# Mixture-of-experts stage: the gathers of further expert pairs moved ahead of their own group, and the four closing products signalling one by one

## What was changed

The two further pairs that come first (those outside the loop over quads) no longer gather anything, and neither do the pairs of a quad between their own steps. In place of that each quad begins with `before_quad`: TensorE gathers its four banks of tokens in one go, and ScalarE and VectorE take them, ahead of the quad's own first pair. The down products of further pairs no longer wait for the copies of gathered banks. The second part of the change is at the end of a layer: each of the four closing products raises `y_done` by one, and VectorE waits for the bank that it is about to read instead of for all four. SyncE's waits on `y_done` stay at 1.

```diff
--- before.py
+++ after.py
@@ -1146,7 +1146,7 @@
                 if not isinstance(v, int) or v > 0:
                     eng.wait_ge(s, v)
 
-            def each_pair(eng, main, tail, total, no_tail=None, after_four=None):
+            def each_pair(eng, main, tail, total, no_tail=None, after_four=None, before_quad=None):
 
                 half = MAIN_PAIRS // 2
                 for n in range(4):
@@ -1170,6 +1170,8 @@
                     with eng.Fori(0, TAIL_STEPS // 2) as i:
                         for k in (1, 2):
                             with eng.If(more > i * 8 + 4 * k):
+                                if before_quad:
+                                    before_quad(i * 4 + (MAIN_PAIRS + 2 * k), k % 2)
                                 for u in range(2):
                                     tail(i * 4 + (MAIN_PAIRS + 2 * k + u), u, k % 2, i * 2 + (half + k))
 
@@ -1267,14 +1269,14 @@
                         act.copy(xgT[0][:, 2 * part:2 * part + 2, :], banks[part][:, :].rearrange("p (k s) -> p k s", k=2)
                                  ).then_inc(xg_act, 1)
 
-                    def take(n, u, v):
+                    def take(n, u, v, turned_pairs=0):
 
                         act.wait_ge(ga_done, n * 2 + 5)
-                        wait(act, gu_done, n)
+                        wait(act, gu_done, n + turned_pairs)
                         act.copy(xgT[1 - v][:, 4 * u:4 * u + 2, :], banks[6][:, :].rearrange("p (k s) -> p k s", k=2)
                                  ).then_inc(xg_act, 1)
 
-                    def pair(n, u, v, m):
+                    def pair(n, u, v, m, further=False):
                         act.wait_ge(gu_done, n + 1)
                         wait(act, u_ready, n)
                         act.activation(SG, banks[4][:, 0:FF], ACT.Silu).then_inc(silu_done, 1)
@@ -1282,7 +1284,8 @@
 
                             act.wait_ge(ssd_done, 1)
                             act.dma_start(gbias, ada_b[l, 5 * D:6 * D].partition_broadcast(P)).then_inc(gate_in, 16)
-                        take(n, u, v)
+                        if not further:
+                            take(n, u, v)
                         wait(act, sc_done, n)
                         act.wait_ge(pT_ready, n + 1)
                         for h in range(2):
@@ -1294,9 +1297,14 @@
                         if n is None:
                             act.wait_ge(table_ready, 1)
                         else:
-                            pair(n, u, v, m)
-
-                    each_pair(act, pair, tail, total_blocks)
+                            pair(n, u, v, m, further=True)
+
+                    def gathered(n, v):
+
+                        for u in range(2):
+                            take(n - 2 + u, u, 1 - v, turned_pairs=1 - u)
+
+                    each_pair(act, pair, tail, total_blocks, before_quad=gathered)
                     if l == 0:
                         act.wait_ge(mid_summed, 1)
                         act.copy(mid_row, banks[5][:, :]).then_inc(row_copied, 1)
@@ -1387,10 +1395,10 @@
                                           gate_parts[:, v, :, :, 0].bitcast(F32), ALU.subtract
                                           ).then_inc(pick_ready, 1)
 
-                    def take(n, u, v):
+                    def take(n, u, v, turned_pairs=0):
 
                         dve.wait_ge(ga_done, n * 2 + 6)
-                        wait(dve, gu_done, n)
+                        wait(dve, gu_done, n + turned_pairs)
                         dve.tensor_copy(xgT[1 - v][:, 4 * u + 2:4 * u + 4, :],
                                         banks[7][:, :].rearrange("p (k s) -> p k s", k=2)).then_inc(xg_dve, 1)
 
@@ -1491,11 +1500,17 @@
                             dve.scalar_tensor_tensor(mid_acc, mid_unit, mid_one, mid_acc, ALU.mult, ALU.add
                                                      ).then_inc(mid_added, 1)
 
-                    each_pair(dve, pair, tail, total_blocks, after_four=add_unit if l == 0 else None)
-
-                    dve.wait_ge(y_done, 1)
+                    def gathered(n, v):
+
+                        for u in range(2):
+                            take(n - 2 + u, u, 1 - v, turned_pairs=1 - u)
+
+                    each_pair(dve, pair, tail, total_blocks, after_four=add_unit if l == 0 else None,
+                              before_quad=gathered)
+
                     for t in range(TT):
                         for h in range(2):
+                            dve.wait_ge(y_done, 2 * t + h + 1)
                             cols = slice(512 * h, 512 * h + 512)
                             tmp = reused[:, 512 * (2 * t + h):512 * (2 * t + h + 1)]
                             dve.tensor_tensor(tmp, banks[2 * t + h][:, :], gate_bc[:, cols], ALU.mult
@@ -1517,6 +1532,11 @@
                     def gather(m, v, part, bank):
 
                         pe.wait_ge(pick_ready, m + 1)
+                        gather_quad(None, v, part, bank)
+
+                    def gather_quad(n, v, part, bank):
+                        if n is not None and part == 0:
+                            pe.wait_ge(o_lo, n * 2)
                         for k in range(2):
                             kk = 2 * part + k
                             for t in range(TT):
@@ -1663,7 +1683,8 @@
                                              gate_parts[:, v, t, 2 * u:2 * u + 2, :].rearrange("p b a -> p (b a)"),
                                              start=(t == 0), stop=(t == 1))
                         last.then_inc(pt_done, 1)
-                        gather(m + 1, 1 - v, 2 * u, banks[6])
+                        if not in_tail:
+                            gather(m + 1, 1 - v, 2 * u, banks[6])
                         pe.wait_ge(u_ready, n + 1)
                         pe.wait_ge(pT_ready, n + 1)
                         for j in range(2):
@@ -1671,7 +1692,8 @@
                         last.then_inc(uT_done, 1)
                         if isinstance(n, int) and n == 0:
                             first_blocks()
-                        gather(m + 1, 1 - v, 2 * u + 1, banks[7])
+                        if not in_tail:
+                            gather(m + 1, 1 - v, 2 * u + 1, banks[7])
                         if isinstance(n, int) and n == 0:
                             block_table()
                         if isinstance(n, int) and n < 2:
@@ -1682,7 +1704,8 @@
                         pe.wait_ge(uT_ready, n + 1)
                         for h in range(2):
 
-                            pe.wait_ge(xg_dve if h else xg_act, n + 3)
+                            if not in_tail:
+                                pe.wait_ge(xg_dve if h else xg_act, n + 3)
                             for j in range(2):
                                 for b in range(2):
                                     last = pe.matmul(banks[6 + h][64 * b:64 * b + 64, :], UT[:, j, 64 * b:64 * b + 64],
@@ -1695,13 +1718,23 @@
                         if n is not None:
                             pair(n, u, v, m, in_tail=True)
 
-                    each_pair(pe, pair, tail, total_blocks, lambda: scatter(MAIN_PAIRS))
+                    def gathered(n, v):
+
+                        for u in range(2):
+                            if u:
+
+                                pe.wait_ge(xg_act, n + 1)
+                                pe.wait_ge(xg_dve, n + 1)
+                            for h in range(2):
+                                gather_quad(n, v, 2 * u + h, banks[6 + h])
+
+                    each_pair(pe, pair, tail, total_blocks, lambda: scatter(MAIN_PAIRS), before_quad=gathered)
 
                     pe.wait_ge(pgb_ready, 1)
                     for b in range(4):
                         last = pe.matmul(banks[b][:, :], zeros[:, :], pick[:, 0].rearrange("p t s -> p (t s)"),
                                          start=False, stop=True, skip_group_check=True)
-                    last.then_inc(y_done, 1)
+                        last.then_inc(y_done, 1)
                     if l == 0:
                         pe.wait_ge(mid_added, KC)
                         for q in range(4):
```

## The program it belongs to

```python
for l in range(DEPTH):
    ...
    x = x + g1 * mix
    h = rms_norm(x, norm2_w[l]) * (1 + sc2) + sh2
    x = x + g2 * moe_ffn(h, ...)

def moe_ffn(h, ...):
    ...
    def expert_block(y, blk):
        tok, g, e = blk
        xb = h_pad[tok]
        u = jax.nn.silu(xb @ w_gate[e]) * (xb @ w_up[e])
        out = u @ w_down[e]
        return y.at[tok].add(out * g[:, None].astype(out.dtype)), None
    ...
    shared = (jax.nn.silu(hf @ ws_gate) * (hf @ ws_up)) @ ws_down
    return (y[:T] + shared).reshape(B, S, D)
```

## Baseline

| | |
|---|---|
| time, median of 3 runs | 1464.92 us (1462.37 to 1465.65) |
| profiled execution | 1463.54 us, its span 1461.4 us |
| mean granted TensorE clock | 0.979 |
| TensorE matmul busy | 1390.7 us (95%) |
| VectorE busy, ScalarE busy | 545.2 us (37%), 280.0 us (19%) |
| gather matmuls, L1524 | 1120, 166.8 us busy |
| output splits, L1472 | 132 |
| gate loads from DMA | 132 |

### One profiled run, no edit

The page is one execution under the profiler, slowest core; times in us unless marked ns, Lnnn a source line. Parts: engine busy times, 40 slices in busy tenths (PEclk is TensorE's granted clock), DMA queues, the critical chain, the costliest instruction groups (busy, mean ns, idle before and its releaser), DMA issues. The chain is left out here.

```text
span 1461.4 us, 18699 instructions
## 1 busy us (share of the span) xinstructions
PE 1390.7 (95%) x6796; PEld 723.8 (50%) x6796; DVE 545.2 (37%) x1245; ACT 280.0 (19%) x556; POOL 34.9 (2%) x44
## 2 busy tenths in 40 slices
PE   4999989999999999999969988999999999999996
PEld 1445445544445444454448854554544545445453
DVE  1367262333333333333334973432232322323223
ACT  1036221111111111111130531111111111111111
POOL 3020000000000000000010000000000000000000
PEclk9899999999999999999979999999999999999998
DMA  9969864999999999999970416689999999999990
GB/s 353 365 243 341 345 285 185 401 421 421 422 422 422 422 422 422 422 422 422 424 299 34 173 58 258 264 331 411 413 419 406 419 411 409 418 413 408 418 410 31
DMA packets 84409, 510.93 MB, mean 350 GB/s; under 512 B 19054, under 2 KB 21149, under 8 KB 25737
## 3 DMA queue, kind: packets, MB, share of 16 engines
q1 hardware_dynamic: 80441, 507.81, 85.7%
q10 hardware_dynamic: 3552, 2.24, 0.5%
q0 software_dynamic: 368, 0.25, 0.1%
HBM read 507.20 MB, written 3.06 MB: 349 GB/s over the span
## 5 line engine op out<-in xcount | busy, mean ns | idle before, releaser
L1650 PE MATMUL bank<-ring,W 128*64 128x512 f32 x1088 | 239.4, 592 | 2.3 <-DVE W L1414 0.9
L1688 PE MATMUL bank<-ring,W 128*64 128x512 f32 x1056 | 241.1, 598 | 0.0
L1650 PE MATMUL bank<-ring,hT 128*64 128x512 f32 x1024 | 225.2, 592 | 0.0
L1472 DVE SCALAR_TENSOR_TENSOR split<-bank,W,split 128x512 fp32r<-128x512 f32 x132 | 99.1, 751 | 190.2 <-ACT split L1290 185.6
L1446 DVE TENSOR_TENSOR W<-W,bank 128x256 f32<-128x256 f32 x66 | 40.9, 619 | 337.5 <-ACT W L1280 337.5
L1524 PE MATMUL bank<-pick,split 128*128 128x256 f32 x1120 | 166.8, 292 | 0.0
L1650 PEld LDWEIGHTS bank<-ring,W 128*64 128x64 f32 x1088 | 79.5, 137 | 155.9 <-issue 155.9
L1650 PEld LDWEIGHTS bank<-ring,hT 128*64 128x64 f32 x1024 | 73.6, 137 | 146.2 <-issue 146.2
L1629 PE MATMUL bank<-split,pickT 128*128 128x512 f32 x528 | 140.5, 408 | 3.3 <-DVE split L1472 3.3
L1524 PEld LDWEIGHTS bank<-pick,split 128*128 128x128 f32 x1120 | 142.3, 190 | 1.0 <-issue 1.0
L1290 ACT ACTIVATE split<-bank,W 128x512 fp32r<-128x512 f32 x132 | 90.7, 687 | 244.0 <-PE bank L1688 244.0
(11 more groups left out here) (266 smaller groups left out, 1043.6 us busy)
## 6 DMA issues: line engine op xcount, KB each, us to landing
ring<-in_exp_w_gate SPq DMA_DIRECT2D x132, 1024.0 KB, 11.0
ring<-in_exp_w_up SPq DMA_DIRECT2D x132, 1024.0 KB, 13.0
ring<-in_exp_w_down SPq DMA_DIRECT2D x132, 1024.0 KB, 11.2
ring<-in_ada_w SPq DMA_DIRECT2D x40, 1024.0 KB, 7.1
W<-in_ada_w SPq DMA_DIRECT2D x8, 1024.0 KB, 16.6
ring<-in_pw_w SPq DMA_DIRECT2D x4, 2048.0 KB, 13.9
ring<-in_w_in SPq DMA_DIRECT2D x4, 1952.0 KB, 12.3
ring<-in_w_out SPq DMA_DIRECT2D x1, 4096.0 KB, 16.0
```

Of the source, the lines that this page charges most:

```text
L1472: dve.scalar_tensor_tensor(O_lo[:, cols], banks[6 + h][:, :], gslot[:, 0:1], O_hi[:, cols].bitcast(F32), ALU.mult, ALU.subtract).then_inc( ...
L1650: last = pe.matmul(banks[4][64 * b:64 * b + 64, :], xgT[v][:, k, c0:c0 + 64], gu(slot(2 * u + b), k), start=(k == 0), stop=(k == KC - 1))
L1688: last = pe.matmul(banks[6 + h][64 * b:64 * b + 64, :], UT[:, j, 64 * b:64 * b + 64], down(slot(2 * u + b), j, h), start=(j == 0), stop=(j ...
```

## Expected

TensorE, 95% busy, was taken to bound the 64 main pairs, whose order stays. Further pairs 0.6, layer 1's close 0.8 and layer 0's close 1.4 us sum to 2.8 us: 1462.1 us, between 1459.5 and 1465.3.

## Timing with the edit

The edit hardly moved the run time (-0.29%).

| | before | changed |
|---|---|---|
| time, median of 22 runs | 1464.91 us | 1460.84 us |
| ratio of the times, 95% interval | 1 | 0.9971 [0.9961, 0.9981] |
| span of the profiled execution | 1461.4 us | 1458.2 us |
| TensorE's branch at L1168, layer 0 and layer 1 | 4.70, 4.77 us | 5.03, 3.32 us |

A forecast was written before the change was run, and what follows sets the result against it.

The forecast's parts named there:

- that lean: Whole kernel: chance 0.47 for a time within 0.2%, 0.44 for faster by over 0.2%, 0.09 for slower.
- the forecast 0.19%: Whole kernel: faster by 2.8 us, or 0.19%, to 1462.1 us.
- 1.4 + 0.8: Layer closes: VectorE starts after one product, not four; about 1.4 us sooner in layer 0, end 0.8 us sooner in layer 1.
- layer 0's gain would be kept: Convolution after layer 0's close: its first matmuls waited 2.36 us for weights, so the 1.4 us gain stays.
- 0.3 us a layer: Further pair of each layer: without its gathers the down products begin 0.3 us sooner, 0.6 us for two layers.
- The step that failed: Ahead of the closing products, both layers: the forecast sum held no term for TensorE's idle time there.
- The way to a slower time: Further pairs, both layers: idle stretches lower the clock, 3.65 us down products take twice as long, about 1469.5 us; slower 0.09.

## Looking back

### Why the prediction was right in its range and missed a term

The prediction gave 1462.1 us with 1459.5 to 1465.3; measured were 1460.84 us. It called a change within 0.2% the likeliest by a little; the measured change is 0.29% faster, so that lean missed. Its interval, 0.19% to 0.39%, just reaches the forecast 0.19%, so the time alone cannot say which term was missed; the traces can.

- **Main cause: the signal for each bank.** With one signal behind all four closing products VectorE started 2.11 us (layer 0) and 1.22 us (layer 1) behind the first of them; with one for each bank it starts 0.53 us behind it in both. That is 1.58 + 0.69 = 2.27 us, where the prediction had 1.4 + 0.8. With only the signals changed the distances were 0.53 and 0.54 us; with only the gathers changed they were 2.11 and 1.42 us. It is worth so much because VectorE's four products take 2.48 us, longer than TensorE's four in either layer, and so everything behind them moves by the earlier start.
- **Part of layer 0's 1.58 us is the clock.** The granted clock over the four products of layer 0 was 0.50 in both traces with one signal, and 0.76, 0.70 and 1.00 in the three with a signal for each bank. TensorE had stood idle for 3.1 to 3.5 us ahead of them in all five. The first product, which comes ahead of every signal of the close, took 0.79 us before and 0.50 us after. At equal clock the signal is worth 0.69 us at full speed (layer 1) and, as an estimate, 2.11 - 0.53 - 0.29 = 1.29 us at half speed. Why the clock fell sooner in some traces is not shown; that the measured 1.58 us came so near the forecast 1.4 owes something to luck.
- **The convolution takes the gain over.** The prediction said that layer 0's gain would be kept because the convolution had waited for weights that the same signal releases. Its first product came 1.39 us sooner, still behind a wait for those weights, now 1.44 us. From the first closing product to it, the two traces with one signal took 17.37 and 16.86 us, the three with a signal for each bank 16.20, 15.20 and 15.37 us: the gain is kept, with a spread of about 1 us. In the profiled execution 1.00 us was then lost to a wait for the shared expert's weights, whose load had moved forward with everything else but took 11.7 us to land instead of 10.7.
- **The gathers were hidden.** The prediction gave 0.3 us a layer to 16 gather products that had kept TensorE busy for some 2.4 us; it was 0.27 us in layer 1 and as much within 0.01 us in layer 0. In layer 1 the down products began 1.05 us behind the transposes' weights in all three kernels without these gathers, and 1.32 and 1.33 us behind them in the two with them. The first half had stood in a wait for the slot choice, which TensorE now spends idle (0.95 us); the second half had overlapped a copy of VectorE.
- **The step that failed: the idle time ahead of the close.** The prediction counted from the first closing product on and left the 3.1 and 3.2 us of idle time of TensorE ahead of it as they were. They are no fixed cost. TensorE runs a branch there that jumps over the code of five pairs which these inputs do not need; while it lasts, blocks of instructions are loaded by DMA, and in all ten cases of five traces the first closing product started 1.45 to 2.05 us behind the landing of the last block. Taking gathers out of the pairs ahead moved the branch and its target; in layer 1 one 16 KB block was loaded instead of two, the branch took 3.32 us instead of 4.77, and the idle time fell from 3.21 to 1.63 us. With the gathers alone changed the branch took 3.49 us there; with products that are never run added to the changed kernel, so that branch and target stood about where they had been, it took 4.70 us again. The prediction had put this term, 1.45 us, at nothing.
- **The way to a slower time did not come.** The idle stretches in the further pair did not lower the clock of the down products: they took 3.65 us before and after in layer 1, at a granted clock of 1.00 in both layers. The 1469.5 us given for it were also too high: the prediction took the products to be twice as long, while its own two times for the close, 2.07 and 1.19 us, are in the ratio 1.74, which gives about 1467.5 us.

The stretches of the traces add up to 2.27 us for the close, 0.54 for the two pairs and 1.45 for the branch of layer 1, together 4.26 us, beside 4.07 measured; with the signal at equal clock it is 3.4 to 4.0 us. Against this stand the 1.00 us of the shared expert's wait and a branch of layer 0 that was 0.33 us longer in the changed kernel (4.70 to 5.03); since the kernel with only the signals changed, where the instructions stand as before, had 5.09 us there, that is not put down to the change. In layer 1 nothing of the gain is lost: from the last scatter to the store of the output it took 9.83 us before and 7.56 us in the changed kernel.

What the single parts are worth in the time of the whole launch was not settled: the signals alone measured a ratio of 0.9987 [0.9973, 1.0001], the gathers alone 0.9993 [0.9982, 1.0004], and both intervals hold no gain too. The split rests on the traces, one for each kernel. About 1 us of the 4.07 can also be the clock of the main pairs: between runs of one kernel 0.001 of the mean granted clock goes with 0.6 to 1.1 us, and the median clock was 0.979 for the changed kernel's runs and 0.978 for 27 runs of the kernel before. In the two profiled executions it was the other way (0.979 before, 0.978 changed), so their 3.2 us are not from a higher mean clock.

### What to carry to other kernels

Where one engine closes several banks and another drains them slower than they are closed, a signal for each bank lets the second start behind the first bank; here that was 0.53 us in place of 1.22 to 2.11, for three more waits on VectorE and no more products. When work is taken away, ask first what the engine would have waited for in its place: of 4.8 us of gathers about 0.54 lay on the path. And when an engine's idle time is put down to "issue" beside a run-time test, look at the line of the branch: a jump over long unrolled code can be a wait of its own, here 3.3 to 5.1 us, and an edit ahead of it can change its length, here by 1.45 us.

### What the hardware showed that was not expected

The same compare-and-branch line took 50 ns on ScalarE and SyncE and 63 ns on VectorE, but 3.32 to 5.09 us on TensorE, in ten cases of five traces. It took 3.32 and 3.49 us in the two cases with one 16 KB block of instructions ahead of the close, and 4.46 to 5.09 us in the eight with two. Where there were two, they overlapped: in layer 1 of the kernel before they took 1.4 and 2.2 us, while the single ones took 0.9 us in the changed kernel and 1.1 us with only the gathers changed. That the places of branch and target decide between one block and two was shown in layer 1 by moving them back; which rule decides it, and why layer 0 kept two blocks in every kernel, stays open.
